# Placing the rounded weight pieces and the experts' stationary operands at other offsets modulo 256 bytes

### What is the reference?

```python
def swiglu(t, wg, wu, wd):
    return (jax.nn.silu(t @ wg) * (t @ wu)) @ wd

def moe_swiglu(h, router, wg, wu, wd):
    ...
    for e in range(N_EXPERTS):
        out = out + combine[:, e:e + 1].astype(t.dtype) * swiglu(t, wg[e], wu[e], wd[e])
    return out.reshape(B, L, D)

def ffn_sublayer(h, shift, scale, gate, w_in, w_out, g, b):
    y = swiglu_2(modulate(h, shift, scale), w_in, w_out)
    return layer_norm_2(ALPHA_2 * h + FFN_RES * gate * y, g, b)
```

### What was edited?

Each of the four places of pieces gets a spacer of 16 floats (64 bytes) ahead of it, and `WL` loses the 32 floats (128 bytes) at its end. Modulo 256 bytes the places stood at 128, 0, 128 and 0 and now stand at 192, 0, 64 and 128; high and low part of a place stand alike. The sum of the spacers is the same modulo 256, so the tiles behind keep their offsets: the dense moving activations stay at 192. The experts' tokens were at 192 in both buffers and are at 0 in one and at 192 in the other; their inner units were at 192, high and low, both in `HIDL`, and are at 0 (high, in `HIDL`) and 64 (low, now in `HIDH`). No instruction is added or taken away.

```diff
-PIECE_APART = 32
+PIECE_APART = 16
...
         for h in range(PIECE_SLOTS):
+            sb(f"APART{h}", [P, PIECE_APART])
             WH.append(sb(f"WH{h}", [P, PIECE_W], F32R))
-            WL.append(sb(f"WL{h}", [P, PIECE_W + PIECE_APART], F32R))
+            WL.append(sb(f"WL{h}", [P, PIECE_W], F32R))
...
-        VHH, VHL = [HIDLF[:, D_EXP * x:D_EXP * (x + 1)].rearrange("p (k c) -> p k c", c=P) for x in range(2)]
+        VHH, VHL = [t[:, at:at + D_EXP].rearrange("p (k c) -> p k c", c=P) for t, at in ((HIDLF, 16), (HIDHF, 4 * D + 32))]
         SEL = HIDLF[:, 2 * D_EXP:4 * D_EXP].rearrange("p (t c) -> p t c", t=2)
-        XV = [t[:, 16:16 + KC * T2].rearrange("p (k a c) -> p k a c", k=KC, a=2) for t in (UHF, ULF)]
+        XV = [t[:, at:at + KC * T2].rearrange("p (k a c) -> p k a c", k=KC, a=2) for t, at in ((UHF, 32), (ULF, 16))]
```

### Where does the old version spend its time?

How to read it: one execution, slowest core, us unless ns; L and a number is a source line. 1 busy time by engine, 2 the same in 40 slices (tenths; PEclk the granted TensorE clock), 3 DMA queues, 4 the chain that set the end, 5 groups by cost and what they waited for, 6 DMA issues and landing times.

```text
span 3046.5 us, 57902 instructions
## 1 busy us (share of the span) xinstructions
PE 2952.6 (97%) x23783; PEld 2738.4 (90%) x23783; DVE 2025.3 (66%) x3168; ACT 1675.8 (55%) x2858; POOL 419.3 (14%) x457
## 2 busy tenths in 40 slices
PE   8999999999999999999999999999999999998998
PEld 8888888889999999997889976998999989996998
DVE  6974447978888888773456637772577635778655
ACT  5654335658788877652444546552455424556544
POOL 0000005000200000320021511440013300141100
PEclk9999999999999999999999999999999999999999
DMA  6436878338999999846787521452455435561463
GB/s 246 143 139 257 329 268 277 111 125 296 337 360 349 374 340 354 293 166 224 288 307 256 194 97 57 140 181 87 156 200 199 160 106 170 193 204 44 138 202 104
DMA packets 127660, 644.87 MB, mean 212 GB/s; under 512 B 18237, under 2 KB 39101, under 8 KB 69862
## 3 DMA queue, kind: packets, MB, share of 16 engines
q1 hardware_dynamic: 117600, 621.41, 57.7%
q0 software_dynamic: 3776, 11.51, 1.2%
q10 hardware_dynamic: 6022, 8.26, 0.8%
HBM read 632.38 MB, written 16.81 MB: 213 GB/s over the span
## 4 chain that ended last, share of the span: by engine, by line
PE 79%; DVE 9%; DMA 6%; ACT 4%; issue 2%; SPq 0%; POOL 0%; ACTq 0%; DVEq 0%
PE PS L1168 57%; PE PS L1329 4%; PE PS L1330 4%; PE PS L1331 4%; DVE WL L2158 3%; DMA RAW<-in_w_gu 2%; PE PS L1209 2%; ACT WH L1694 2%; PE PS L1543 1%; PE PS L1557 1%; DMA RAW<-in_w_dn 1%; DVE CONV L2586 1%; PE PS L1571 1%; PE PS L1439 1%; DMA MRAW<-in_w_mod 1%
## 5 line engine op out<-in xcount | busy, mean ns | idle before, releaser
L2158 DVE TENSOR_TENSOR WL<-RAW,WH 128x1024 fp32r<-128x1024 f32 (+1 forms) x1094 | 1284.8, 1180 | 689.0 <-ACT WH L1694 676.9
L1694 ACT ACTIVATE WH<-RAW 128x1024 fp32r<-128x1024 f32 (+1 forms) x1094 | 1086.4, 997 | 734.3 <-PE PS L1168 643.4
L1168 PE MATMUL PS<-UH,WH 128*128 128x256 f32 (+2 forms) x3968 | 1148.8, 290 | 30.1 <-DVE UL L2403 14.7
L1168 PE MATMUL PS<-UL,WH 128*128 128x256 f32 (+2 forms) x3968 | 1132.6, 285 | 0.0
L1168 PE MATMUL PS<-UH,WL 128*128 128x256 f32 (+2 forms) x3968 | 1132.4, 285 | 0.0
L1168 PEld LDWEIGHTS PS<-UH,WH 128*128 128x128 f32 x3968 | 751.3, 189 | 65.0 <-issue 28.5
L1168 PEld LDWEIGHTS PS<-UL,WH 128*128 128x128 f32 x3968 | 751.0, 189 | 7.7
L1168 PEld LDWEIGHTS PS<-UH,WL 128*128 128x128 f32 x3968 | 750.8, 189 | 6.9
L1168 PE MATMUL PS<-HIDH,WH 128*128 128x256 f32 (+2 forms) x1144 | 353.6, 309 | 0.0
L1168 PE MATMUL PS<-HIDH,WL 128*128 128x256 f32 (+2 forms) x1144 | 350.0, 306 | 0.0
L1168 PE MATMUL PS<-HIDL,WH 128*128 128x256 f32 (+2 forms) x1144 | 350.0, 306 | 0.0
(11 more groups left out here) (269 smaller groups left out, 4002.8 us busy)
## 6 DMA issues: line engine op xcount, KB each, us to landing
RAW<-in_w_gu SPq DMA_DIRECT2D x291, 1024.0 KB, 5.6
RAW<-in_w_dn SPq DMA_DIRECT2D x104, 704.0 KB, 4.1
RAW<-in_w_dn SPq DMA_DIRECT2D x44, 1024.0 KB, 7.3
MRAW<-in_w_mod SPq DMA_DIRECT2D x36, 1024.0 KB, 7.2
CB<-in_w_mod SPq DMA_DIRECT2D x36, 1024.0 KB, 7.0
RAW<-in_w_in SPq DMA_DIRECT2D x30, 1024.0 KB, 8.3
RAW<-in_w_na SPq DMA_DIRECT2D x20, 1024.0 KB, 4.9
RAW<-in_w_dn SPq DMA_DIRECT2D x22, 768.0 KB, 6.3
```

The costliest lines, as they stand in the source:

```text
L1168: last = pe.matmul(ps, w, m, start=first, stop=final)
L1694: act.activation(wh, raw, ACT.Copy).then_inc(s_hi, 1)
L2158: dve.tensor_tensor(wl, raw, wh.bitcast(F32), ALU.subtract).then_inc(s_lo, 1)
```

### How long did it take before?

| | |
|---|---|
| median of 3 runs | 3043.07 us (3037.91 to 3047.67) |
| profiled execution, its own time | 3048.36 us |
| profiled execution, span | 3046.5 us |
| TensorE matmul busy | 2952.6 us (97%) |
| TensorE weight load busy | 2738.4 us (90%) |
| VectorE busy | 2025.3 us (66%) |
| ScalarE busy | 1675.8 us (55%) |
| mean granted clock | 0.988 of full speed |
| HBM read | 632.38 MB, 213 GB/s over the span with the writes |

### Did it help?

Slower: a run takes 1.2% more time than it did.

The changed kernel takes 3079.31 us (3077.84 to 3081.64, 4 runs) against 3044.59 us before (3037.91 to 3047.67, 4 runs): ratio 1.0125, 95% interval 1.0113 to 1.0137, slower by 35 us. The span of the profiled execution grew from 3046.5 to 3076.3 us.

The account below looks back on a forecast made before the run. TensorE, busy 97% of the span, was taken to set the time. An estimated 11 us dense loss stood against some 6 us possible gain; no exact sum was given for 3052 us, range 3015 to 3085.

Parts of the forecast that it names:

- The sign: Whole kernel: a small loss, with little confidence in its sign; faster 0.36, same 0.26, slower 0.38.
- the dense term: Dense 256-column matmuls (11,040 with inner-unit and mix ones): can mostly lose, a quarter at 4 ns more, an estimated 11 us.
- an unseen distance: Operand pairs 0 or 128 bytes apart, in half of the pieces after the change; cost assumed between the two known ones.
- the two seen ones: Operand pairs 64 bytes apart, one way or the other; the way round was said to matter by 3 to 4 ns.
- the 272-column stages kept their mean: Dense 272-column stages: mean unchanged if the new distances cost between the known ones; 24 matmuls took 2.96 or 3.04 us.
- The experts' mean: Expert matmuls: mean, 279 ns long, kept if new distances cost between the known ones; 1 ns gained if both were good.
- the way to a faster kernel that was named: Distances 0 and 128 save in every stage, down to pure column streaming for one piece in four, ending near 3025 us.

### Why was the prediction right in its sign and too small in its size?

The prediction was 3052 us, slower by 9 us, with a range of 3015 to 3085; the kernel took 3079.31 us against 3044.59 before, slower by 35 us. The sign was in part luck: slower had a chance of 0.38 and faster 0.36, and the loss came from other prices than the one it was forecast from.

**The main cause.** The loss is in the pitch of TensorE's dense 256-column matmuls behind the expert stage: their mean start-to-start distance (the pitch) went from 114 to 118 ns, those stages from 1798.2 to 1828.9 us. (In those stages a piece is the stationary operand of 15 to 24 matmuls. Places are in bytes modulo 256; the moving activations stand at 192.) With the pieces' places changed and the experts' operands left alone the kernel took 3079.2 us (ratio 1.0119 to the kernel before on that chip); with the experts' operands changed and the pieces left alone 3044.42 us (1.0017). About 10,700 such matmuls at 3.9 ns more are some 41 us by this sum, of which those stages show 31 and the whole span 30: TensorE's idle time fell by 9 us meanwhile, from 93.9 to 85.1 us.

Two things make the pitch longer, and some 60% of it is the first.

- *The new distances.* In these 256-column stages a stationary piece 0 or 128 bytes (modulo 256) from the moving activations ran long in every case counted: 119.9 ns on the mean at distance 0 and 118.5 at 128, where the same two buffers had 114.5 before. With all pieces at these two distances the whole kernel took 3091.3 us (ratio 1.0173), every feed-forward behind the experts at 119 ns. What counts is the distance between the two operands: with that same move of the pieces, the two projections whose moving operand starts 64 bytes further went from 119.4 to 115.0 and from 119.1 to 114.0 ns, as their distances became 64. The engines that write the pieces do not make it: the piece at distance 0 has 120.0 ns with both of them at rest and 119.7 with both at work.
- *What they hand on.* At 64 bytes either way this 256-column stream has two pitches that keep themselves going, 113 and 118 ns, and a piece takes over that of the piece ahead of it. With all four places at 128 the pieces stayed long in 360 of 360 cases and short in 8 of 8, and the kernel took 3066.17 us (1.0079) without any new distance; with all at 0 it was 224 of 224 and 142 of 142. Apart from gaps (a wait, or a few matmuls on other operands in between), what makes a long stream short is a step from another place to a piece at 0: in the kernel before the step from 128 to 0 did so in 10 of 11 cases, and in 30 of 42 where the gap lay inside the piece at 128; the following step to 128 kept the short pitch (179 of 181). So before the change a gap mostly cost one piece; after it each round of four places makes two long pieces, the one at 128 takes the long pitch over from the one at 64 (93 of 93), and only the one at 0 gets free of it, in 45 of 92. Those 45 are the ones whose first matmul started 120 ns or more after the last of the piece ahead; of the 47 with a shorter step none got free. Behind the experts the two buffers that stand 64 bytes away before and after went from 113.9 ns to 117.9 (moved from 0 to 128) and 115.9 (still at 0). Their share of the growth there is 6.1 of 15.5 ns (the sum over the four buffers).

The step in the prediction that failed is the size of the dense term. Its "a quarter of them at 4 ns more is an estimated 11 us" had one of the two new distances costing something and the old ones unchanged. Measured: the new distances cost 4.0 and 5.4 ns, on half of the matmuls, and pieces at the old ones cost 2 to 4 ns more as well; the term was 31 us in the span of those stages. Behind it lay two premises that did not hold. One was that an unseen distance costs something between the two seen ones: in these stages the two seen ones were both at 113 to 114, and the new ones lay above both. Nor were they unseen: in the trace before, the two projections just ahead of the experts, with their moving operand at 0, already ran at the distances 0 and 128, at 119.4 and 119.1 ns. Some 5 ns on half of the 10,700 matmuls are an estimated 27 us from those two figures. The other, not written out, was that a distance has a price of its own: the chip carries a state from one piece to the next. The trace before showed it already, one gap deep. These are the first matmuls of a piece at 128 behind a gap in its last feed-forward, of the piece at 0 behind it and of the next one at 128:

```profile
2861.79 0.47 PE L1168 MATMUL PS<-UH,WH 128*128 128x256 f32 x1
...
2864.80 0.28 PE L1168 MATMUL PS<-UH,WH 128*128 128x256 f32 x1
...
2867.54 0.28 PE L1168 MATMUL PS<-UH,WH 128*128 128x256 f32 x1
```

The first ran at 118 ns behind its start, the second fell to 113 after four matmuls (2.74 us for 24), and the pieces at 128 after that ran at 113.

What held: TensorE is what bounds the kernel, and only the pitch moved (its busy time up by 38.6 us, that of VectorE and ScalarE within 2.1 us, the granted clock 0.988 and 0.989); the dense 256-column stages had most to lose, as they already ran at their lowest pitch; and the 272-column stages kept their mean (125.1 to 125.6 ns). The experts' mean did not quite stay: 116.6 to 117.8 ns, but their stage took 554.9 us against 556.5, so that cost nothing visible in the span. That the new distances might save in every stage, the way to a faster kernel that was named, did not happen; at 512 columns the stages' means fell by 0.4 to 1.4 ns of 232 (distances up to 260 ns).

Beside the Trainium skill: its page "TensorE: Matmul & The Clock Gate", section "Wait — 56ns, not 53.3ns?", gives the start-to-start distance of back-to-back matmuls at TensorE's full clock as their columns over 2.4 GHz and about 2.5 ns, which for 256 columns is an estimated 109 ns. The float32 stream here has a lowest steady pitch of 113.3 ns (2.72 us for 24), at a granted clock of 0.99, and 118 to 120 in its longer ones; the measurements decide. The same page of the Trainium skill, section "Step-by-step: what each phase is for", says that two independent SBUF read ports feed the moving operand and the weight load, so that the one takes no read bandwidth from the other. In these runs the place of the one beside the other does count: with the pieces moved by 64 bytes and nothing else, the pitch went from 114 to 119 ns.

What stays open is why. No run shows in what unit the two reads meet, why the short and the long pitch hold themselves, why a step to 0 can free a stream and none of the steps to 128 did, or why the step of 120 ns tells the two cases apart. In the dense stages behind the experts only the pieces were moved; the activations with the pieces left in place were not tried.

### What carries over to other kernels?

Where TensorE is busy all the time and loads a new stationary tile for each matmul, measure the pitch from start to start by stage and by operand address before moving a buffer: a tile's offset modulo 256 bytes from the other operand was worth 4 to 5 ns in 114, and the layout 35 us of 3045 in this kernel. Judge a layout by the whole sequence of places, as a piece can inherit the pitch of the one ahead of it: alternate places that recover (128 and 0 against 192 here) beat four places alike at either one of them (3055.2 us at 0, 3066.2 at 128). And when rows show two levels, do not interpolate for a third case: look for a stage of the same trace that already has it, as the two projections had here.

### What was not expected of the hardware?

- Two self-sustaining pitches for one and the same instruction stream: 113 and 118 ns at 64 bytes' distance, kept over 40 us and more until a gap (all places at 0: 2.72 us a piece ahead of a gap at 2865 us, 2.83 behind it and 2.82 at 2908). In that gap TensorE did not wait; it ran two matmuls on other operands.
- The best distance is not the same for all shapes. All places at 128 lost 27.3 us in the dense stages and took 13.0 us off the expert stage (556.5 to 543.5 us, pitch 116.6 to 114.4 ns), where the piece moves and the tokens stand at 192; that stage's gain was seen in one profiled execution. With all places at 0 the 272-column stages had 123.4 ns against 125.1 and the stages up to the experts took 686.5 us against 691.8, in one profiled execution as well; at 512 columns the distance 0, the worst at 256, had the lowest pitch after the change, 227.6 ns against 229.2 to 233.4 at the others.
